# Summing a mixture-of-experts layer by row-to-token products, with smaller expert units

### What is the reference?

```python
idx, w = route(h, w_router, router_bias)      # top 8 of 64 for each token
# rows are grouped by expert; src is a row's token, w_s its weight
def run_step(args):
    src_s, exp_s, w_s = args
    xb = h[src_s]
    a = jnp.einsum('nmd,ndf->nmf', xb, w_gate[exp_s])
    b = jnp.einsum('nmd,ndf->nmf', xb, w_up[exp_s])
    y = jnp.einsum('nmf,nfd->nmd', jax.nn.silu(a) * b, w_down[exp_s])
    return y * w_s[..., None]
routed = jax.ops.segment_sum(y.reshape(n_rows, -1), src, num_segments=T)
return routed + shared
# then x = x + gt2 * out, and after layer 1 the final rmsnorm
```

### What was edited?

In layer 1 the scatter, the rows in DRAM and their read-back are gone. When a unit's down products have left PSUM, VectorE builds a matrix `back` (128 rows by 256 tokens: a row's routing weight in the column of its token, 0 elsewhere), TensorE multiplies it with the unit's rows in four products (two token tiles, two halves of the width), and VectorE adds each of them to a sum in SBUF. The up products use one PSUM bank in place of two by turns, and a unit's down products follow its own up products, with the four products of the unit before placed around the transposes of the hidden rows. The units of layer 1 become 4 singles, 18 pairs and 6 units of four experts with 32 rows each, 28 in all. In layer 0 place 4 has a second unit for its rows 128 to 255, with no reload of weights. The hunks below stand in the order of the file: SyncE, GpSimd, ScalarE, VectorE, TensorE. The table of extra blocks counts rows by each place's capacity.

```diff
-    sizes = [1] * 4 + [1, 1, 2] * 15 if active_tiles(layer) == TILES else [2, 2] + ([1] + [2] * 7) * 4
+    sizes = [1] * 4 + [1, 1, 2] * 15 if active_tiles(layer) == TILES else [2, 2] + [1, 2, 2, 4, 2, 2, 4, 2, 2, 4] + [2, 1, 2, 1] + [2, 2, 4, 2, 2, 4, 2, 2, 4, 2] + [2, 1]
...
+        if n == FIXED and active_tiles(layer) == TILES:
+            todo.append((n,))
...
+def summed(layer):
+    return active_tiles(layer) == LATENT_TILES
...
+def first_row(layer, i):
+    todo = expert_units(layer)
+    return P if i and todo[i] == todo[i - 1] else 0
...
+def fresh(layer, i):
+    return () if first_row(layer, i) else expert_units(layer)[i]
...
+        back = view(U + 3712, 2 * LATENT_TILES * P, 2, LATENT_TILES * P)
+        y_acc = x_rows[:, LATENT_TILES:2 * LATENT_TILES, :]
+        acc_bank = [banks[n] for n in (0, 1, 3, 0)]
...
+        def up_bank(l, i):
+            return banks[2] if summed(l) else banks[2 + i % 2]
...
+                    if summed(l):
+                        refill_down(i)
+                    elif i:
                         refill_down(i - 1)
...
+                if summed(l):
+                    pool_linked(pool.memset(x_g, 0.0))
...
-                    if i:
+                    if i and not summed(l):
                         pool.wait_ge(S["y_ready"], 2 * i)
                         scatter((i - 1) % 2, (i - 1) % LISTS).then_inc(S["scattered"][(i - 1) % 2], 16)
...
+                    if summed(l):
+                        ge(act, S["combined"], 4 * (i - 1))
+                        act.activation(y_g[:, i % 2, 0:512], banks[6][:, :], ACT.Copy).then_inc(S["y_ready"], 1)
+                        return
...
+                def make_back(x, c):
+                    dve.tensor_scalar(back[:, x, :], slots_iota[:, 0:N * P], listed[:, c, 3:4], listed[:, c, 2:3], ALU.is_equal, ALU.mult).then_inc(S["back_ready"], 1)
+
+                def add_up(i):
+                    for q in range(4):
+                        to = y_acc[:, q // 2, q % 2 * 512:q % 2 * 512 + 512]
+                        dve.wait_ge(S["combined"], 4 * i + q + 1)
+                        if isinstance(i, int) and i == 0:
+                            dve.tensor_copy(to, acc_bank[q][:, :]).then_inc(S["added"], 1)
+                        else:
+                            dve.wait_ge(S["added"], 4 * i + q - 3)
+                            dve.tensor_tensor(to, to, acc_bank[q][:, :], ALU.add).then_inc(S["added"], 1)
...
+                    if summed(l):
+                        ge(dve, S["combined"], 4 * (i - 1))
+                        dve.tensor_copy(y_g[:, i % 2, 512:], banks[7][:, :]).then_inc(S["y_ready"], 1)
+                        dve.wait_ge(S["idx_ready"], i + 1)
+                        make_back(i % 2, i % LISTS)
+                        return
...
+                    for t in range(N):
+                        linked(dve.tensor_tensor(y_acc[:, t, :], y_acc[:, t, :], mods[:, 0, 2, :], ALU.mult))
+                        dve.tensor_tensor(x_rows[:, t, :], x_rows[:, t, :], y_acc[:, t, :], ALU.add).then_inc(S["x_done"], 1)
...
+                def combine(i, q):
+                    if q == 0:
+                        pe.wait_ge(S["y_ready"], 2 * (i + 1))
+                        pe.wait_ge(S["back_ready"], i + 1)
+                    if q == 3:
+                        pe.wait_ge(S["added"], 4 * i + 1)
+                    x = i % 2 if isinstance(i, int) else 0
+                    pe.matmul(acc_bank[q][:, :], back[:, x, q // 2 * P:q // 2 * P + P], y_g[:, x, q % 2 * 512:q % 2 * 512 + 512],
+                              start=True, stop=True).then_inc(S["combined"], 1)
...
-                    up(todo[i], i % 2, banks[2 + i % 2]).then_inc(S["gu_filled"], 1)
+                    up(todo[i], i % 2, up_bank(l, i)).then_inc(S["gu_filled"], 1)
                     if i + AHEAD < n_units:
                         make_list(i + AHEAD)
-                    if i:
+                    if i and summed(l):
+                        if i + 1 < n_units:
+                            pe.wait_ge(S["xt_drained"], 2 * (i + 2))
+                        combine(i - 1, 0)
+                        combine(i - 1, 1)
+                    elif i:
                         down_step(i - 1)
                     pe.wait_ge(S["hid_ready"], 2 * (i + 1))
                     ge(pe, S["ht_drained"], i)
                     flip_hid().then_inc(S["ht_filled"], 1)
+                    if summed(l):
+                        if i:
+                            combine(i - 1, 2)
+                            combine(i - 1, 3)
+                        down_step(i)
```

More of the change, by code:

```diff
@@ L117, in expert_units @@
         todo.append(tuple(range(n, n + size)))
+        if n == FIXED and active_tiles(layer) == TILES:
+            todo.append((n,))
         n += size
     return todo
+def summed(layer):
+    return active_tiles(layer) == LATENT_TILES
 def unit_of(layer):
     return {n: i for i, ns in enumerate(expert_units(layer)) for n in ns}
-def capacities(layer):
-    return [P // len(ns) for ns in expert_units(layer) for n in ns]
+def first_row(layer, i):
[3 more added lines that the diff above has]
+    return () if first_row(layer, i) else expert_units(layer)[i]
+def capacities(layer):
+    rows = [0] * EXPERTS
+    for ns in expert_units(layer):
+        for n in ns:
+            rows[n] += P // len(ns)
+    return rows
 def wanted_ranks(layer):
[L135 to L138, removed]
+    rows, fixed = capacities(layer), list(range(FIXED))
+    others = sorted(range(FIXED, EXPERTS), key=lambda n: (-rows[n], n))
+    places = fixed + others if rows[0] == P else others + fixed
     return {n: rank for rank, n in enumerate(places)}
@@ L319, in build @@
         h2_d = [nc.dram_tensor(f"h2_d{l}", [active_tiles(l) * P, D], F32, kind="Internal").ap() for l in range(DEPTH)]
-        expert_rows = [nc.dram_tensor(f"expert_rows{l}", [active_tiles(l) * P * TOP_K, D], F32, kind="Internal").ap() for l in range(DEPTH)]
+        expert_rows = [nc.dram_tensor(f"expert_rows{l}", [active_tiles(l) * P * TOP_K, D], F32, kind="Internal").ap() for l in range(DEPTH) if not summed(l)]
         x_rows = sb("x_rows", [P, TILES, D])
@@ L433, in build @@
         over = small[0:EXPERTS, 145:145 + TILES]
+        filled = small[:, 149:150]
         ends = cmp_a.rearrange("p a b c -> p (a b c)")
@@ L501, in layer_sems @@
                 "gu_filled", "sig_ready", "hid_ready", "ht_filled", "ht_drained",
-                "d_filled", "y_ready", "e_w", "e_x", "rows_back", "last_gain_in", "x_done", "x_done_pool", "gate_in", "out_ready",
+                "d_filled", "y_ready", "e_w", "e_x", "last_gain_in", "x_done", "gate_in", "out_ready",
+                *(("back_ready", "combined", "added") if summed(l) else ("rows_back", "x_done_pool")),
             )}
             many = {name: [sem(f"{name}{s}_{l}") for s in range(n)]
-                    for name, n in (("gu_in", 4), ("dn_in", 4), ("gathered", 4), ("scattered", 2), ("y_in", 4))}
+                    for name, n in (("gu_in", 4), ("dn_in", 4), ("gathered", 4), *(() if summed(l) else (("scattered", 2), ("y_in", 4))))}
             return {**named, **many}
@@ L564, in _ @@
             for dst, name in ((ident, "k_ident"), (strict, "k_strict"), (slots_iota, "k_iota"), (ends_rhs, "k_ends"),
-                              (lane, "k_lane"), (tie, "k_tie"), (half_row, "k_half")):
+                              (lane, "k_lane"), (tie, "k_tie")):
                 sp.dma_start(dst[:, :], a[name]).then_inc(const_in, 16)
-            for dst, name in ((wanted, "k_wanted"), (fills, "k_fills"), (key_of, "k_key_of")):
+            for dst, name in ((wanted, "k_wanted"), (fills, "k_fills"), (key_of, "k_key_of"), (steps, "k_steps")):
                 sp.dma_start(dst[:, :, :], a[name]).then_inc(const_in, 16)
@@ L634, in refill_down @@
                 def refill_down(i):
-                    for n in todo[i]:
+                    for n in fresh(l, i):
                         if n >= FIXED:
@@ L668, in _ @@
                         load_block(o)
+                if summed(l):
+                    continue
                 sp.wait_ge(S["rows_back"], 1)
@@ L799, in _ @@
                     block_gather(0)
+                if summed(l):
+                    with pool.If(n_extra > 1):
+                        with pool.Fori(1, n_extra) as o:
+                            block_gather(o)
+                    continue
                 pool.wait_ge(S["y_ready"], 2 * n_units)
@@ L844, in norm_tile @@
                 if l:
-                    act.wait_ge(L[l - 1]["x_done"], (t + 1) * (4 - len(POOL_QTRS)))
-                    act.wait_ge(L[l - 1]["x_done_pool"], (t + 1) * len(POOL_QTRS))
+                    if summed(l - 1):
+                        act.wait_ge(L[l - 1]["x_done"], t + 1)
+                    else:
+                        act.wait_ge(L[l - 1]["x_done"], (t + 1) * (4 - len(POOL_QTRS)))
```

(84 more changed lines are left out.)

21 lines of the change are left out of this document (14 added, 7 removed).

### Where does the old version spend its time?

One profiled execution on the slowest core, in us unless ns is written; L12 is line 12 of the kernel. 1 busy time (PEld: TensorE's weight loads), 2 busy tenths in 40 slices (PEclk: granted clock), 3 DMA queues, 4 the chain that ended last, 5 costly groups with the idle time before them and its releaser, 6 DMA issues.

```text
span 1901.7 us, 19093 instructions
## 1 busy us (share of the span) xinstructions
PE 1599.7 (84%) x6726; PEld 752.4 (40%) x6727; DVE 594.8 (31%) x1446; ACT 320.2 (17%) x710; POOL 279.8 (15%) x307
## 2 busy tenths in 40 slices
PE   2999879999999999999997285987987978888780
PEld 1445334544444444444443143544433333333330
DVE  1123454553222222222221374545211211112116
ACT  1222322101111111111111022421111111111110
POOL 1011120001211111111111230000111111111103
PEclk9999989999999999999998687998988989999995
DMA  9554655407899999999996566125799999999976
GB/s 380 206 203 174 243 209 207 161 33 270 348 415 418 409 411 406 389 398 389 377 388 253 198 199 231 67 90 221 308 421 420 407 420 418 411 411 398 414 290 201
DMA packets 128305, 580.59 MB, mean 305 GB/s; under 512 B 24497, under 2 KB 50290, under 8 KB 71122
## 3 DMA queue, kind: packets, MB, share of 16 engines
q1 hardware_dynamic: 90738, 466.28, 61.1%
q0 software_dynamic: 33936, 103.54, 14.5%
q10 hardware_dynamic: 3536, 9.54, 1.3%
HBM read 568.72 MB, written 48.30 MB: 324 GB/s over the span
## 4 chain that ended last, share of the span: by engine, by line
PE 76%; issue 8%; DVE 7%; DMA 5%; ACT 1%; SPq 1%; ACTq 1%; POOL 0%; DVEq 0%; POOLq 0%
PE bank L1833 33%; PE bank L1841 16%; PE bank L1580 14%; PE bank L1821 4%; PE bank L1749 2%; DVE ring L1158 2%; DMA mods<-in_w_mod 2%; PE bank L1595 2%; DMA ring<-in_w_in 2%; PE bank L1546 2%; PE bank L1846 1%; PE bank L1704 1%; DMA expert_rows<-arena,row_idx 1%; PE bank L1739 1%; DMA ring<-expert_rows 1%
## 5 line engine op out<-in xcount | busy, mean ns | idle before, releaser
L1833 PE MATMUL bank<-ring,arena 128*64 128x512 f32 (+1 forms) x2064 | 631.0, 632 | 98.5 <-issue 88.3
L1833 PEld LDWEIGHTS bank<-ring,arena 128*64 128x64 f32 (+1 forms) x2064 | 238.8, 161 | 431.2 <-issue 429.9
L1841 PE MATMUL bank<-ring,arena 128*64 128x512 f32 (+1 forms) x1032 | 310.2, 603 | 1.4 <-ACT arena L1001 0.8
L1580 PE MATMUL bank<-ring,arena 128*128 128x512 f32 (+3 forms) x720 | 285.7, 553 | 19.9 <-ACT arena L880 9.5
L1448 DVE TENSOR_TENSOR arena<-arena,bank 128x256 f32<-128x256 f32 x83 | 35.0, 421 | 649.1 <-PE bank L1833 562.2
L759 POOL DMA_INDIRECT arena<-h_d,row_idx x84 | 99.4, 1183 | 926.7 <-PE bank L1821 770.5
L1580 PEld LDWEIGHTS bank<-ring,arena 128*128 128x128 f32 x720 | 133.7, 196 | 159.6 <-issue 131.1
L1841 PEld LDWEIGHTS bank<-ring,arena 128*64 128x64 f32 (+1 forms) x1032 | 108.4, 154 | 139.2 <-issue 137.6
L996 ACT ACTIVATE arena<-bank 128x256 f32<-128x256 f32 x83 | 31.8, 383 | 653.7 <-PE bank L1833 653.7
L1595 PE MATMUL bank<-ident,arena 128*128 128x128 f32 (+1 forms) x382 | 60.5, 295 | 76.0 <-issue 34.6
L1433 DVE TENSOR_SCALAR arena<-bank,listed 128x512 f32<-128x512 f32 x83 | 62.3, 751 | 197.2 <-PE bank L1841 197.2
(11 more groups left out here) (201 smaller groups left out, 1040.3 us busy)
## 6 DMA issues: line engine op xcount, KB each, us to landing
ring<-in_w_gate SPq DMA_DIRECT2D x129, 1024.0 KB, 10.1
ring<-in_w_up SPq DMA_DIRECT2D x129, 1024.0 KB, 20.3
ring<-in_w_down SPq DMA_DIRECT2D x129, 1024.0 KB, 23.5
mods<-in_w_mod POOLq DMA_DIRECT2D x41, 1024.0 KB, 4.9
ring<-expert_rows SPq DMA_DIRECT2D x18, 1024.0 KB, 8.8
ring<-in_w_out SPq DMA_DIRECT2D x2, 4096.0 KB, 15.2
arena<-expert_rows SPq DMA_DIRECT2D x6, 1024.0 KB, 6.5
ring<-in_w_in SPq DMA_DIRECT2D x1, 4736.0 KB, 34.4
```

The lines of the kernel that those rows point to most:

```text
L1580: mm = pe.matmul(b[:, 0:cols], lhs(k), rhs(k), start=(k == 0), stop=(k == n - 1))
L1833: mm = pe.matmul(split(bank[part, :], (2, FE)), x_gT[:, x, k, part], slot_gu(w)[:, :, k, :], start=(k == 0), stop=(k == DK - 1))
L1841: mm = pe.matmul(banks[6 + c][part, :], hid_T[:, x, k, part], slot_dn(w)[:, k, 512 * c:512 * c + 512], start=(k == 0), stop=(k == 1))
```

### What were the times without the change?

| what | value |
|---|---|
| runs | 1908.68, 1906.55, 1900.59 us, median 1906.55 |
| profiled execution | 1903.51 us, span 1901.7 us |
| busy PE / DVE / ACT / POOL | 1599.7 / 594.8 / 320.2 / 279.8 us |
| bytes moved | 580.59 MB, mean 305 GB/s |
| PE, us busy in 500 to 600 us (layer 0's expert loop) | 100.00, DMA share 1.00 |
| PE, us busy in 1500 to 1600 us (layer 1's expert loop) | 82.56, DMA share 1.01 |
| indirect row gathers (line 759) | 84, for 83 units |

### What was expected?

The prediction took layer 1's loop to be bound by the DMA engines, with TensorE nearly full in layer 0's loop. Gains of 31 (end), 8 (layer 1) and 15 (layer 0) made 54 us, so 1853 us, range 1826 to 1880.

### Faster or slower?

The edit saved 1.4% of the run time.

The changed kernel takes 1878.05 us (median of 4 runs, 1875.28 to 1880.06), the kernel before 1906.44: a ratio of 0.9864 by the fast runs, 95% interval 0.9842 to 0.9886 (the two medians divided give 0.985). It is faster by 28 us, a gain of 1.4 to 1.5% that the interval keeps clear of none; forecast were 53. The profiled execution's span fell from 1901.7 to 1878.1 us.

The account below looks back on a forecast made before the run.

Parts of the forecast that it names:

- the end of the run: Behind the last down product: scatter, read-back and VectorE adds go, 48.4 us become an estimated 17, giving back about 31 us.
- layer 0: Second unit replaces the extra block: about 25 us leave the end, some 10 come back in the loop, net 15.
- layer 1's loop: Loop over layer 1's experts, bound by DMA: up to 20 us leave with the scatter, 8 us of them left as gain.
- the allowance for everything that the change adds: Layer 1's loop: summing products, full weight slots and singles beside pairs leave 8 of the scatter's 20 us.
- The term for the scatter: Layer 1's loop: without the scatter some 8 MB of 190 leave the DMA engines, up to 20 us.
- a tie: Layer 1's pairs: summing products bring TensorE to about 15.5 us, as much as a pair's weights need on the DMA engines.
- the danger: Layer 1: six units of four hold all four weight slots; in the slower case (0.03, 1965 us) they starve the DMA queue.
- its likely case: Whole kernel: faster, chance 0.94, at 1853 us, with 8 us gained in layer 1's loop despite the units of four.

Follow-up runs that it names:

- run 31: Not a run label: the words are from "the end of the run 31 us", the forecast gain of 31 us at the end of the run.

### Why was the prediction half right?

The prediction gave three terms: the end of the run 31 us, layer 0 15 us, layer 1's loop 8 us, together 54 us of gain. It was faster, but by 28 us only, and the 1878.05 us lie just inside the upper end of the stated range, 1880. The missing 25 us come from layer 1's loop: there the allowance for everything that the change adds, 12 us, measured 45.7 us.

**The end of the run: right within 2 us.** Forecast was that the path behind the last down product falls from 48.4 to 17 us, since the scatter, the read-back of 9.58 us and the adds over eight rows go. Measured were 18.95 us, 29.4 less.

**Layer 0: near, by other amounts.** Forecast were 25 us less at its end and 10 us more in its loop for the second unit. Measured by stretches: from the first up product to the start of the read-back 22.1 us less, made of 27.1 less behind the last down product of the loop's own units (31.6 to 4.5) and 5.0 more ahead of it, the price of the second unit, which reloads no weights; then 9.5 us more up to layer 1's first up product. That give-back was not foreseen: the extra block had also been the time in which the next layer's input weights came in, and without it they and the read-back share the DMA engines (first rows after 19.35 us in place of 10.65). With the second unit alone taken out the first rows came after 10.56 us again, the kernel took 1887.97 us in place of 1878.05, and the stretches differed by 9.8 us. So the net, 12.6 us by the stretches, came near the 15 partly by luck: the second unit cost 5 us and not 10, which made up for half of a give-back of 9.5 us that the forecast did not have.

**Layer 1's loop: the step that failed.** The prediction took 20 us for the scatter and allowed 12 us for everything new. The loop, from layer 1's first up product to the end of its last down product, went from 517.9 to 538.9 us. The runs give the account, each row from one profiled execution; the changed loop in a second kernel, which differs in layer 0 only, took 535.7 us, 3.2 less, so that is the noise of a row:

| step | loop, us | effect |
|---|---|---|
| kernel before | 517.9 | |
| the same, scatter moves no rows | 493.2 | -24.7 |
| on-chip sum in place of the scatter, pairs for each four, its products cut to 32 of 512 columns | 509.7 | +16.5 |
| on-chip sum with pairs, whole products | 525.8 | +16.1 |
| the change: six units of four | 538.9 | +13.1 |

The term for the scatter was sound, 24.7 us for 20. The allowance of 12 us for the rest measured 45.7. This is the main cause of the missing 25 us: what the DMA engines gained when the scatter went was spent, nearly twice over, on a loop that no longer keeps them full.

Part one, the summing products. The prediction worked out 15.5 us of TensorE for a pair and called it "as much as its weights need". One period of a pair was 15.6 us in the trace, and its 6.3 MB take 15.0 us at the 420 GB/s of the full slices, so TensorE needs a little more than the weights do. It then treated a tie as nearly free. With only pairs and singles TensorE was busy for all of 1350 to 1840 us at the full 2.4 GHz, and the DMA share was 0.89 in the stretch with most singles: a single costs TensorE 15.3 us and the DMA engines 7.5. Cutting the products to 32 of 512 columns, most of the sum left out, gave back 16.1 us there (1871.83 to 1852.75 us, ratio 0.9808 to 0.9732).

Part two, the units of four. The prediction named the danger, that they hold all four slots, and priced it at almost nothing in its likely case. Here are the DMA issues around the first of them (start us, us, operation), and then the engines (stretch in us, its length, busy us of PE, PEld, DVE, ACT and POOL with their instructions, granted clock, DMA share, GB/s):

```profile
1396.84 0.81 SPq L644 DMA_DIRECT2D ring<-in_w_down  x2
1412.65 0.33 SPq L639 DMA_DIRECT2D ring<-in_w_gate  x1
```

```profile
1398.00:1403.00 5.00, 0.00 (x0) 0.01 (x1) 0.95 (x2) 0.52 (x1) 0.00 (x0) 0.80 1.01 423
1403.00:1408.00 5.00, 4.98 (x28) 1.41 (x32) 0.00 (x0) 0.00 (x0) 0.00 (x0) 0.52 1.01 418
1408.00:1411.00 3.00, 3.00 (x36) 0.95 (x32) 0.00 (x0) 0.00 (x0) 0.00 (x0) 1.00 1.01 421
1411.00:1415.00 4.00, 4.00 (x27) 1.67 (x20) 1.89 (x4) 0.61 (x2) 0.00 (x0) 1.00 0.55 162
1415.00:1421.00 6.00, 6.00 (x44) 2.29 (x42) 2.82 (x8) 0.76 (x2) 0.99 (x1) 1.00 1.00 422
1421.00:1427.00 6.00, 0.31 (x4) 0.23 (x4) 1.13 (x3) 0.60 (x1) 0.00 (x0) 0.82 1.02 423
```

TensorE idles for 5 us until the fourth expert's weights are in (1398 to 1403). The clock falls with the idle time and is 0.52 at 1403 to 1408, so near 1.2 GHz, and the up products of the four take 9.42 us where a pair's took 7.09 at 2.4. The last loads before them are the down weights asked for at 1396.84; no gate or up weight can be asked for until the up products end, and the next one is at 1412.65. By then the down weights are through, so the DMA engines fall to a share of 0.55 and 162 GB/s (1411 to 1415), 1.8 us of standstill in 4, and TensorE next idles for the pair behind (1421 to 1427). Both engines wait for each other once for each unit of four. With each four split into two pairs the kernel took 1871.83 us, and its loop was 13.1 us shorter in spite of six more units; with the four kept, but the rows scattered and the loads in the old order, down weights behind the next gate and up weights, the kernel took 1944.65 us and its loop 568.5.

What the prediction assumed of the expert products themselves held as far as the trace shows it: four experts' down products took 3.64 us, a pair's 3.65. The up products of four never ran without a wait before them; the first four's took 9.42 us and those of the pair behind, after a like wait, 9.49. The Trainium skill, page "TensorEngine Tiling (Array Packing)", section "Theoretical Speedup", has up to four times for a size of 32 and below; the down products agree with it, as a single expert's took 3.60 us and four experts' 3.64. The time of the units of four was lost around these products, not in them.

Part three is found in place but not in cause. The on-chip sum with pairs and 32-column products was still 16.5 us above the loop without a scatter. In both, the DMA engines were full for most of the loop (416 and 418 GB/s from 1350 to 1580 us). They differ in two places. From 1580 to 1660 us, at and behind two singles that stand close together in the new list, the DMA engines moved 388 GB/s in place of 415, worth 5 us. And behind the last load the new form needs 20 us to end the loop (the DMA engines stop at 1813, the last down product ends at 1832.8), where the old one needs 8 (1823 to 1830.7), 12 us more; the new list ends with a single, the old one with a pair. In the new form TensorE also waited 27.3 us, in 32 places, for the hidden rows that VectorE multiplies, since a unit's down products now follow its own up products. Which of the order in which singles and pairs stand, the order within a unit, the single bank for up products, or VectorE's adds costs the 16.5 us was not tried alone.

### What carries over to other kernels?

When traffic is taken from a loop that the DMA engines bound, the gain is capped by the next engine's period: work out both periods for each kind of unit, and where they tie, expect loss, since here four slots did not even out singles that stood close together. A unit that uses every slot of a ring at once stops the prefetch for as long as its products run; before merging units, count how many slots stay free for the next load. Work that looks like dead time (here an extra block) may be the cover of a transfer, so look what else was under way in it.

### What was not expected of the hardware?

Dropping the rows of a scatter of 8.4 MB (2048 rows of 4 KB) took 24.7 us from a loop whose DMA engines were full, where the bytes at 420 GB/s come to 20. Layer 1's changed loop took 538.9 us in one kernel and 535.7 in another that differs in layer 0 only, so the 4.7 us between scatter and bytes are hardly clear of noise. The other surprise came with the summing products cut to 32 of 512 columns in the changed kernel, which took 2.6 us of TensorE's work out of each unit for a gain of 13.5 us in all: about 73 us less work became, in good part, 19 us more waiting at the up products (77 to 96 us) and 22 us at the hidden rows, and the granted clock of 1350 to 1830 us went from 0.90 to 0.89.
